# A two-layer decoder trunk on one core: the last expert unit in two transfers, bf16 products at the last waits, the result stored by quarters

## The chip, the core and the metric

One core of a Trainium2 chip runs the whole program. The metric is the device time of one execution in microseconds (us); the median of three runs of the kernel before is 1231.0 us. Engines are named as in the profile: PE is TensorE (PEld its weight loads), DVE is VectorE, ACT is ScalarE, POOL is GpSimd, SP is SyncE, which here issues nearly all transfers (SPq is its queue of them).

## What is computed

The reference runs two decoder layers on 256 tokens of width 1024, all in float32. Each layer has two attention branches that are merged by gates, and then a channel mixer: a dense SwiGLU in layer 0, and in layer 1 eight SwiGLU experts of which each token uses two. The change concerns the end of the expert part alone:

```python
def moe_swiglu(h, router_w, w_gu, w_down):
    logits = jnp.einsum('bsd,de->bse', h, router_w, preferred_element_type=jnp.float32)
    top_v, top_i = lax.top_k(logits, EXPERT_TOPK)
    probs = jax.nn.softmax(top_v, axis=-1)
    ...
    for e in range(N_EXPERTS):
        y = y + gate[..., e:e + 1].astype(h.dtype) * swiglu(h, w_gu[e], w_down[e])
    return y
```

The layer's result is x plus this y, and x is what the kernel stores.

## The kernel before

**Items, pieces, units.** The experts are worked off one after another as items 0 to 7. The tokens of an item are gathered into two or three groups (`groups_of(i)`; item 7 has two). Expert weights come from DRAM in units of 128 rows by 2816 float32 columns (1408 KB), each by one transfer of SP into one of 12 slots, with a semaphore for each slot (`unit_in`). An item takes 24 units: two pieces (c = 0, 1) of 8 units for gate and up, and of 4 for the down product. There are 192 units in all; unit 191 is the last, and lies in slot 11. SP may issue unit n once TensorE has used unit n - 12 (`e_used`).

**The down product.** `down_block` (L1302) multiplies one block of 256 columns of a unit with one slice of the hidden values of a group; a unit holds 11 such blocks (`E_BLOCKS`), and a piece has 11 steps k of four strips s, so 44 blocks. One float32 product stands as two MATMUL records in the trace. Where a unit is used for the first time (group 0, its block 0), `down_unit` waits for the unit's semaphore. Group 0 of item 7 sums into bank 6 of the PSUM (ps6), group 1 into bank 7.

**The last piece.** `down_last` (L1333) does piece 1 of item 7. For k = 0 to 7 it goes through both groups at each k. For k = 8 to 10 it does all of group 0 first (the last block of unit 190, then the 11 blocks of unit 191), signals `y_done`, and then does group 1:

```python
for g in range(n):
    for k in range(apart, KT_D):
        for s in range(STRIPS):
            last = down_block(i, c, k, g, s, g == 0)
    if g == n - 2:
        last.then_inc(y_done, 1)
```

**After the last piece.** ACT scales each group's rows by their gates (`results`, L1722; group 0 after `y_done`, group 1 after `e_used`) and signals `y_out`. PE then spreads the rows back to their tokens (`spread_rows`, L1290, 16 records for each group, group 0 first, each group after its `y_out`) into banks 0 to 3, one bank for each quarter of the 1024 columns. DVE adds the four banks to x in four instructions (`add_rows`, L2143), and signals `rows_added` after the second and the fourth. SP stores x in two halves of 512 columns (L755), each after its signal, and waits for both to land. The programs of ITEMS 8 and up run only where an expert has more tokens than its groups hold, and are skipped here.

**The order of the work** is written out by hand: each engine's program is one list, and each engine does its own in order.

## Time and profile before

| | us |
|---|---|
| median of 3 runs (lowest to highest) | 1231.0 (1230.82 to 1231.1) |
| the profiled execution, span from its first to its last instruction | 1231.4 |
| of it PE busy | 1195.9 |
| DVE busy | 445.9 |
| ACT busy | 381.3 |
| POOL busy | 71.8 |

The profile is of one execution. What it gives of that execution's time is its span, 1231.4 us; that is 0.4 us above the median of the runs. Its part 2 cuts the span into 40 equal slices and shows for each the share of busy time of every engine and of the 16 DMA engines in tenths, TensorE's granted clock in tenths of full speed (2.4 GHz), and what was moved. A timeline shows instructions in order of time, equal neighbours merged, with the idle time of their engine ahead of them and what ended it. The chain that ended last is followed back from the last instruction to what released it. A stretch table gives the engines' busy time, the granted clock and the share of DMA in each stretch of the span.

### The profile page before, as it was taken

The numbers are of one execution on the slowest core, as the hardware profiler recorded it, in microseconds if no ns is written. First come the engines' busy times: TensorE is split into PE (matmuls) and PEld (weight loads), VectorE is DVE, ScalarE is ACT, GpSimd is POOL, SyncE is SP. The second block draws the span as 40 slices with busy tenths as digits, with TensorE's granted clock in tenths as the row PEclk, the third lists the DMA queues.
The fourth block names the chain that finished last, engine by engine and source line by source line (L and its number), as shares of the span: only waits on it lengthen the run. The fifth ranks groups of instructions, "written<-read, shape, count | busy, mean of one in ns | idle before, by whom it ended". The sixth has DMA issues, their size and how long they took to land.

```text
span 1231.4 us, 27855 instructions
## 1 busy us (share of the span) xinstructions
PE 1195.9 (97%) x12520; PEld 802.7 (65%) x12520; DVE 445.9 (36%) x756; ACT 381.3 (31%) x640; POOL 71.8 (6%) x85
## 2 busy tenths in 40 slices
PE   9999999999999999999999999999997999999976
PEld 7877788888889877787566645644553445445533
DVE  4776665644446676665111101210211012101001
ACT  6698846443337598842000000000000000000000
POOL 0520000000001420000000000000000000000000
PEclk9999999999999999999999999999999999999999
DMA  8643544755445643579999999999999999999993
GB/s 277 222 137 104 171 171 140 239 201 175 150 157 190 212 136 103 172 260 419 425 422 423 421 422 420 423 422 422 423 423 420 423 420 423 423 420 423 423 423 144
DMA packets 73775, 376.31 MB, mean 306 GB/s; under 512 B 7370, under 2 KB 11124, under 8 KB 49076
## 3 DMA queue, kind: packets, MB, share of 16 engines
q1 hardware_dynamic: 72416, 371.04, 77.0%
q8 instruction: 101, 1.65, 0.5%
q0 software_dynamic: 864, 2.36, 0.5%
q10 hardware_dynamic: 372, 1.07, 0.2%
q14 instruction: 22, 0.18, 0.0%
HBM read 372.35 MB, written 2.10 MB: 304 GB/s over the span
## 4 chain that ended last, share of the span: by engine, by line
PE 84%; DMA 12%; ACT 2%; SPq 1%; DVE 1%; issue 1%; DVEq 0%; ACTq 0%
PE ps L1274 26%; PE ps L1307 13%; PE ps L780 12%; PE ps L782 12%; PE ps L781 12%; DMA m_unit<-in_experts_dram 8%; DMA s_unit<-in_experts_dram 3%; PE ps L1290 1%; PE ps L912 1%; PE ps L965 1%; SPq L716 1%; PE ps L905 1%; PE ps L901 1%; PE ps L938 1%; ACT w_hi L1420 1%
## 5 line engine op out<-in xcount | busy, mean ns | idle before, releaser
L1274 PE MATMUL ps<-s_unit,eT 128*32 128x352 f32 x3936 | 300.7, 459 | 5.6 <-DMA s_unit<-in_experts_dram 5.6
L1274 PEld LDWEIGHTS ps<-s_unit,eT 128*32 128x32 f32 x3936 | 138.3, 110 | 155.4 <-issue 111.7
L1763 DVE TENSOR_TENSOR w_lo<-raw,w_hi 128x2048 fp32r<-128x2048 f32 (+3 forms) x93 | 197.1, 2125 | 110.9 <-ACT w_hi L1420 110.3
L1420 ACT CAST w_hi<-raw 128x2048 fp32r<-128x2048 f32 (+3 forms) x93 | 165.5, 1783 | 120.1 <-PE ps L782 105.3
L780 PE MATMUL ps<-w_hi,hT_hi 128*128 128x512 f32 (+1 forms) x464 | 179.8, 387 | 1.7 <-DVE w_lo L2039 0.9
L782 PE MATMUL ps<-w_hi,hT_lo 128*128 128x512 f32 (+1 forms) x464 | 176.5, 380 | 0.0
L781 PE MATMUL ps<-w_lo,hT_hi 128*128 128x512 f32 (+1 forms) x464 | 175.9, 379 | 0.0
L1708 ACT ACTIVATE e_act<-ps 128x352 f32<-128x352 f32 x42 | 19.5, 463 | 500.1 <-PE ps L1274 500.1
L1307 PE MATMUL ps<-s_unit,hidT 128*32 128x256 f32 x1936 | 119.0, 383 | 3.7 <-DMA s_unit<-in_experts_dram 3.7
L1274 PE MATMUL ps<-m_unit,eT 128*32 128x352 f32 x1440 | 110.8, 459 | 5.6 <-DMA m_unit<-in_experts_dram 5.5
L2187 DVE TENSOR_TENSOR e_act<-e_act,ps 128x352 f32<-128x352 f32 x42 | 21.2, 504 | 258.0 <-ACT e_act L1708 256.9
L1307 PE MATMUL ps<-m_unit,hidT 128*32 128x256 f32 x1760 | 110.0, 380 | 4.6 <-DMA m_unit<-in_experts_dram 4.5
L780 PEld LDWEIGHTS ps<-w_hi,hT_hi 128*128 128x128 f32 x464 | 87.2, 188 | 16.6 <-DVE w_lo L1763 1.3
L1307 PEld LDWEIGHTS ps<-s_unit,hidT 128*32 128x32 f32 x1936 | 69.4, 111 | 43.8 <-DMA s_unit<-in_experts_dram 6.1
L782 PEld LDWEIGHTS ps<-w_hi,hT_lo 128*128 128x128 f32 x464 | 87.1, 188 | 16.2
L781 PEld LDWEIGHTS ps<-w_lo,hT_hi 128*128 128x128 f32 x464 | 87.3, 188 | 14.6
L1307 PEld LDWEIGHTS ps<-m_unit,hidT 128*32 128x32 f32 x1760 | 65.4, 110 | 46.2 <-issue 5.8
L1274 PEld LDWEIGHTS ps<-m_unit,eT 128*32 128x32 f32 x1440 | 52.4, 110 | 60.8 <-issue 36.6
L2169 DVE STREAM_TRANSPOSE eT<-h_scaled 128x256 f32<-128x256 f32 x18 | 6.7, 419 | 138.0 <-PE ps L1274 138.0
L2365 POOL DMA_INDIRECT h_scaled<-h_rows_dram,rows_next x18 | 17.3, 961 | 512.7 <-DVE mix L2154 509.3
L1722 ACT ACTIVATE h_scaled<-ps,mix 128x256 f32<-128x256 f32 x21 | 8.7, 472 | 116.9 <-PE ps L1307 116.9
L1410 ACT COPY mix<-ps 128x384 f32<-128x384 f32 (+2 forms) x80 | 37.2, 512 | 12.6 <-PE ps L938 10.5
(221 smaller groups left out, 1159.2 us busy)
## 6 DMA issues: line engine op xcount, KB each, us to landing
s_unit<-in_experts_dram SPq DMA_DIRECT2D x128, 1408.0 KB, 30.8
m_unit<-in_experts_dram SPq DMA_DIRECT2D x64, 1408.0 KB
raw<-in_w_in_dram SPq DMA_DIRECT2D x28, 1024.0 KB, 5.4
raw<-in_dense_w_gate_up_dram SPq DMA_DIRECT2D x20, 1024.0 KB, 5.2
raw<-in_dense_w_down_dram SPq DMA_DIRECT2D x9, 1024.0 KB, 4.9
raw<-in_w_out_dram SPq DMA_DIRECT2D x8, 1024.0 KB, 4.9
raw<-in_w_in_dram SPq DMA_DIRECT2D x8, 672.0 KB, 4.6
raw<-in_w_branch_a_dram SPq DMA_DIRECT2D x4, 1024.0 KB, 5.0
```

Source lines behind the costliest of these rows:

```text
L716: sp.dma_start(units[n % SLOTS][:, :], a["experts"][e, place]).then_inc(unit_in[n % SLOTS], 16)
L780: pe.matmul(out_, l_hi, w_hi[q][:, cols], start=first, stop=False, skip_group_check=True)
L781: pe.matmul(out_, l_hi, w_lo[q][:, cols], start=False, stop=False, skip_group_check=True)
L782: return pe.matmul(out_, l_lo, w_hi[q][:, cols], start=False, stop=final, skip_group_check=True)
L1274: last = pe.matmul(ps[2 * g + gu][strip(q), 0:PIECE], eT[:, g, STRIP * b:STRIP * (b + 1)], unit[:, at:at + PIECE], start=b == 0, stop=b == ...
L1307: last = pe.matmul(ps[bank][strip(s), at:at + QUARTER], hidT[c][:, g, STRIP * k:STRIP * (k + 1)], unit[:, blk * QUARTER:(blk + 1) * QUARTE ...
L1410: act.copy(dst, src).then_inc(drained[t_.bank], 1)
L1420: act.copy(w_hi[u % SPLIT][:, 0:SIZE[u]], raw[u % RAW][:, 0:SIZE[u]]).then_inc(hi_ready, 1)
L1708: act.activation(e_act[:, g, :], ps[2 * g][:, 0:PIECE], ACT.Silu).then_inc(e_silu, 1)
L1763: dve.tensor_tensor(w_lo[q][:, 0:m], raw[u % RAW][:, 0:m], w_hi[q][:, 0:m].bitcast(F32), ALU.subtract).then_inc(split, 1)
L2187: dve.tensor_tensor(e_act[:, g, :], e_act[:, g, :], ps[2 * g + 1][:, 0:PIECE], ALU.mult).then_inc(hid_done, 1)
L2365: pool.indirect_dma_start(x_rows[:, g, :], None, h_quarters, bass.IndirectOffsetOnAxis(rows_next[:, g:g + 1], 0)).then_inc(rows_in, 16)
```

## The change

It does four things, all at the end of the program.

1. Unit 191 comes by two transfers: its first 1792 columns (7 blocks, k = 8 and 9) signal the slot's semaphore, its last 1024 (4 blocks, k = 10) signal a new one, `rest_in`.
2. `down_last` goes through both groups at every k, to the end. It waits for `rest_in` ahead of k = 10.
3. Ahead of the first use of unit 191 it puts 8 products of bf16 constants (128 x 256, into bank 5, which item 7 does not use), and ahead of the wait for `rest_in` 4 more. Their results are not read.
4. DVE signals `rows_added` after each of its four adds, and SP stores x in four quarters of 256 columns, each after its signal. The waits of others on `rows_added` count by four for each item in place of two.

```diff
+FILLS = (8, 4)
+LAST_PART = (E_BLOCKS - STRIPS) * QUARTER
...
-                sp.dma_start(units[n % SLOTS][:, :], a["experts"][e, place]).then_inc(unit_in[n % SLOTS], 16)
+                if n < NEXP * PER_ITEM - 1:
+                    sp.dma_start(units[n % SLOTS][:, :], a["experts"][e, place]).then_inc(unit_in[n % SLOTS], 16)
+                    return
+                for cols, landed_ in ((slice(0, LAST_PART), unit_in[n % SLOTS]), (slice(LAST_PART, E_UNIT), rest_in)):
+                    sp.dma_start(units[n % SLOTS][:, cols], a["experts"][e, place, :, cols]).then_inc(landed_, 16)
...
-            for half in range(2):
-                cols = slice(half * 512, (half + 1) * 512)
-                sp.wait_ge(rows_added, last * 2 + (half + 1))
+            for q in range(STRIPS):
+                cols = slice(q * QUARTER, (q + 1) * QUARTER)
+                sp.wait_ge(rows_added, last * STRIPS + (q + 1))
                 sp.dma_start(out[0, :, cols].rearrange("(t p) c -> p t c", p=P), x[:, :, cols]).then_inc(x_out, 16)
...
             def down_last(i, c):
 
                 n = groups_of(i)
-                whole = STRIPS * KT_D // E_BLOCKS * E_BLOCKS - E_BLOCKS
-                apart = whole // STRIPS
-                for k in range(apart):
+                for k in range(KT_D):
+                    if k == KT_D - 1:
+                        for _ in range(FILLS[1]):
+                            pe.matmul(ps[5][:, 0:2 * P], before_, both_, start=True, stop=True)
+                        pe.wait_ge(rest_in, 16)
                     for g in range(n):
                         if k == 0:
                             pe.wait_ge(hidT_set, stage_no(i, c, g))
                         for s in range(STRIPS):
-                            down_block(i, c, k, g, s, g == 0)
-                for g in range(n):
-                    for k in range(apart, KT_D):
-                        for s in range(STRIPS):
+                            if g == 0 and STRIPS * k + s == STRIPS * KT_D - E_BLOCKS:
+                                for _ in range(FILLS[0]):
+                                    pe.matmul(ps[5][:, 0:2 * P], before_, both_, start=True, stop=True)
                             last = down_block(i, c, k, g, s, g == 0)
-                    if g == n - 2:
-                        last.then_inc(y_done, 1)
+                        if k == KT_D - 1 and g == n - 2:
+                            last.then_inc(y_done, 1)
...
-                for half in range(2):
-                    for q in (2 * half, 2 * half + 1):
-                        xs = x[:, :, q * QUARTER:(q + 1) * QUARTER]
-                        last = dve.tensor_tensor(xs, xs, view(q, NT, QUARTER), ALU.add)
-                    last.then_inc(rows_added, 1)
+                for q in range(STRIPS):
+                    xs = x[:, :, q * QUARTER:(q + 1) * QUARTER]
+                    dve.tensor_tensor(xs, xs, view(q, NT, QUARTER), ALU.add).then_inc(rows_added, 1)
```

On PE the rows from the last block of unit 190 on (`s_unit6_72`; `s_unit7_73` is unit 191, ps6 is group 0, ps7 group 1) stand in this order before:

```order
L1307 MATMUL ps6<-s_unit6_72,hidT_1_79 32x256
L1307 MATMUL ps6<-s_unit7_73,hidT_1_79 32x256 [waits unit11_in]
L1307 MATMUL ps6<-s_unit7_73,hidT_1_79 32x256 x10
L1307 MATMUL ps7<-s_unit6_72,hidT_1_79 32x256
L1307 MATMUL ps7<-s_unit7_73,hidT_1_79 32x256 x11
L1290 MATMUL ps0<-h_scaled,spread_76 128x256 [waits y_out,spread_set]
```

There are 23 products between the one wait and the spread, 11 of them for group 0 and ahead of the other 12. In the changed kernel the same place reads:

```order
L1314 MATMUL ps6<-s_unit6_72,hidT_1_79 32x256
L1357 MATMUL ps5<-cst 128x256 x8
L1314 MATMUL ps6<-s_unit7_73,hidT_1_79 32x256 [waits unit11_in]
L1314 MATMUL ps6<-s_unit7_73,hidT_1_79 32x256 x2
L1314 MATMUL ps7<-s_unit6_72,hidT_1_79 32x256
L1314 MATMUL ps7<-s_unit7_73,hidT_1_79 32x256 x3
L1314 MATMUL ps6<-s_unit7_73,hidT_1_79 32x256 x4
L1314 MATMUL ps7<-s_unit7_73,hidT_1_79 32x256 x4
L1349 MATMUL ps5<-cst 128x256 x4
L1314 MATMUL ps6<-s_unit7_73,hidT_1_79 32x256 [waits rest_in]
L1314 MATMUL ps6<-s_unit7_73,hidT_1_79 32x256 x3
L1314 MATMUL ps7<-s_unit7_73,hidT_1_79 32x256 x4
```

Now 15 products stand behind the first wait and 8 behind the second, and group 0 ends 4 products ahead of group 1 in place of 12.

On SP, at the end of the program, the stores of x stand so before:

```order
L755 DMA out_dram<-x_res 128x2x512 [waits rows_added]
L754 REGISTER_ALU
L755 DMA out_dram<-x_res 128x2x512 [waits rows_added]
L346 UNCONDITIONAL_BRANCH [waits x_out]
```

and so in the changed kernel:

```order
L762 DMA out_dram<-x_res 128x2x256 [waits rows_added]
L761 REGISTER_ALU
L762 DMA out_dram<-x_res 128x2x256 [waits rows_added]
L761 REGISTER_ALU
L762 DMA out_dram<-x_res 128x2x256 [waits rows_added]
L761 REGISTER_ALU
L762 DMA out_dram<-x_res 128x2x256 [waits rows_added]
L348 UNCONDITIONAL_BRANCH [waits x_out]
```

Two stores with rows of 512 columns became four with rows of 256, each with a wait of its own. Nothing else on SP moved but the one transfer more for unit 191, right behind its first part.

## Rows read from the trace of the kernel before

**Rows 1.** The page's part 2: clock, DMA share and rate in 40 slices.

```profile
PEclk9999999999999999999999999999999999999999
DMA  8643544755445643579999999999999999999993
GB/s 277 222 137 104 171 171 140 239 201 175 150 157 190 212 136 103 172 260 419 425 422 423 421 422 420 423 422 422 423 423 420 423 420 423 423 420 423 423 423 144
```

**Rows 2.** The chain that ended last, 1195 to 1226 us: start, us, what.

```profile
1182.31 36.10 DMA s_unit<-in_experts_dram
1218.40 0.04 issue
1218.45 4.48 PE ps L1307 x46
1222.92 1.98 PE ps L1290 x32
...
1224.93 0.33 DVE x_res L2143
```

**Rows 3.** Timeline, 1205 to 1232 us: start, us, engine, line [idle before].

```profile
1210.16 2.79 PE L1307 MATMUL ps<-s_unit,hidT 128*32 128x256 f32 x46 [0.43 <-DMA s_unit<-in_experts_dram]
...
1213.53 2.79 PE L1307 MATMUL ps<-s_unit,hidT 128*32 128x256 f32 x46 [0.58 <-DMA s_unit<-in_experts_dram]
...
1218.45 4.48 PE L1307 MATMUL ps<-s_unit,hidT 128*32 128x256 f32 x46 [2.13 <-DMA s_unit<-in_experts_dram]
...
1221.13 0.47 ACT L1722 ACTIVATE h_scaled<-ps,mix 128x256 f32<-128x256 f32 x1 [28.01 <-PE ps L1307]
...
1222.85 2.01 PE L1290 MATMUL ps<-h_scaled,spread 32*128 32x256 f32 x32
1222.98 0.47 ACT L1722 ACTIVATE h_scaled<-ps,mix 128x256 f32<-128x256 f32 x1 [1.37 <-PE ps L1307]
1224.93 2.48 DVE L2143 TENSOR_TENSOR x_res<-x_res,ps 128x512 f32<-128x512 f32 x4 [20.39 <-PE ps L1290]
1226.24 1.59 SPq L755 DMA_DIRECT2D out_dram<-x_res  x2
```

**Rows 4.** Stretch table, busy us (records) of PE, PEld, DVE, ACT, POOL; clock, DMA, GB/s.

```profile
1213.50:1214.50 1.00, 0.97 (x20) 0.63 (x24) 0.00 (x0) 0.00 (x0) 0.00 (x0) 1.00 0.49 197
...
1216.50:1217.50 1.00, 0.00 (x0) 0.00 (x0) 0.00 (x0) 0.00 (x0) 0.00 (x0) 1.00 0.05 23
1217.50:1218.50 1.00, 0.05 (x4) 0.06 (x8) 0.00 (x0) 0.00 (x0) 0.00 (x0) 1.00 0.03 11
1218.50:1218.70 0.20, 0.20 (x7) 0.11 (x10) 0.00 (x0) 0.00 (x0) 0.00 (x0) 0.99 0.00 0
1218.70:1220.00 1.30, 1.30 (x20) 0.66 (x16) 0.00 (x0) 0.00 (x0) 0.00 (x0) 0.50 0.00 0
1220.00:1222.00 2.00, 2.00 (x24) 1.01 (x20) 0.00 (x0) 0.47 (x1) 0.00 (x0) 0.50 0.00 0
...
1222.20:1223.00 0.80, 0.80 (x18) 0.30 (x14) 0.00 (x0) 0.02 (x1) 0.00 (x0) 1.00 0.09 20
```

**Rows 5.** DMA queues, 1211 to 1219 us.

```profile
q8 instruction: 1, 0.02, 0.8%
```

**Rows 6.** Timeline of PE, 1196 to 1220 us and 570 to 573 us.

```profile
1196.68 1.91 PE L1307 MATMUL ps<-m_unit,hidT 128*32 128x256 f32 x26 [0.94 <-DMA m_unit<-in_experts_dram]
1198.52 2.87 PE L1290 MATMUL ps<-h_scaled,spread 32*128 32x256 f32 x48
...
1208.69 1.04 PE L1307 MATMUL ps<-s_unit,hidT 128*32 128x256 f32 x14
...
571.02 1.25 PE L1203 MATMUL ps<-cst 128*128 128x256 bf16 x10
```

**Rows 7.** Groups by shape: operation xcount | busy us, mean ns of one | idle before.

```profile
L1203 PE MATMUL ps<-cst 128*128 128x256 bf16 x10 | 1.3, 272 | 0.0
```

**Rows 8.** DMA in 40 slices of 1226.5 to 1231 us, and its issues (KB, us to landing).

```profile
GB/s 0 0 0 0 0 18 364 382 382 400 364 364 437 346 364 255 492 346 383 437 291 437 437 291 437 364 364 400 346 328 219 0 18 18 18 164 0 0 0 0
DMA packets 545, 1.07 MB, mean 237 GB/s; under 512 B 32, under 2 KB 32, under 8 KB 544
...
out_dram<-x_res SPq DMA_DIRECT2D x2, 512.0 KB, 3.2
```

**Rows 9.** DMA in 40 slices of 324 to 328 us: loads in pieces of 1 KB.

```profile
GB/s 0 0 0 0 41 113 123 133 225 143 113 205 369 348 348 338 277 318 410 338 420 348 246 164 41 41 61 41 31 10 0 0 0 0 0 0 0 0 0 0
DMA packets 544, 0.52 MB, mean 131 GB/s; under 512 B 32, under 2 KB 544, under 8 KB 544
```

**Rows 10.** The stores' line L755: us from issue to landing.

```profile
DMA to landing us min/median/max: 2.9/3.2/3.6
```

More of the change, by code:

```diff
@@ L550, in trunk @@
         unit_in = [sem(f"unit{r}_in") for r in range(SLOTS)]
+        rest_in = sem("rest_in")
         e_used = sem("e_used")
@@ L751, in _ @@
                         load_late(e + k * NEXP, e)
-            for half in range(2):
-                cols = slice(half * 512, (half + 1) * 512)
-                sp.wait_ge(rows_added, last * 2 + (half + 1))
+            for q in range(STRIPS):
+                cols = slice(q * QUARTER, (q + 1) * QUARTER)
+                sp.wait_ge(rows_added, last * STRIPS + (q + 1))
                 sp.dma_start(out[0, :, cols].rearrange("(t p) c -> p t c", p=P), x[:, :, cols]).then_inc(x_out, 16)
-            sp.wait_ge(x_out, 16 * 2)
+            sp.wait_ge(x_out, 16 * STRIPS)
         @block.tensor
@@ L1267, in gate_up_e @@
                                 if i > 1:
-                                    pe.wait_ge(rows_added, 2 * (i - 1))
+                                    pe.wait_ge(rows_added, STRIPS * (i - 1))
                             if c == 0:
@@ L1331, in down_e @@
                             last.then_inc(y_done, 1)
+            before_ = con("earlier").bitcast(BF16)
+            both_ = cst[:, CONST["earlier"][0]:CONST["ones"][1]].bitcast(BF16)
             def down_last(i, c):
                 n = groups_of(i)
-                whole = STRIPS * KT_D // E_BLOCKS * E_BLOCKS - E_BLOCKS
-                apart = whole // STRIPS
-                for k in range(apart):
+                for k in range(KT_D):
[3 more added lines that the diff above has]
+                        pe.wait_ge(rest_in, 16)
                     for g in range(n):
@@ L1386, in _ @@
                     pe.wait_ge(y_out, groups_before(i))
-                    pe.wait_ge(rows_added, i * 2)
+                    pe.wait_ge(rows_added, i * STRIPS)
                     places(i + 1)
```

## The prediction

> **What bounds the kernel now.** I read the page's slices first [rows 1]. From slice 18 (about 550 us) to the end DMA is at nine tenths or more and moves some 422 GB/s: the expert part runs at the rate at which weights arrive, and only the last slice falls off. So nothing in the change can gain before the weights have all come, and only the stretch behind them is open. Next the chain that ended last [rows 2]: it runs through the transfers of the units until 1218.40, then through 46 records of the down product, 32 of the spread, the adds and the stores. The last unit's landing starts everything behind it; from there to the end of the span (1231.4) are 13.0 us.
>
> The timeline shows how PE meets the last three units [rows 3]. It waits for each; unit 189 is there at 1210.16 and unit 190 at 1213.53, 3.37 us later, which is the time in which the slowest DMA engine delivers its share of a unit. Unit 191 comes 4.9 us after unit 190. The stretch table [rows 4] shows that at the end this is one engine's matter: from 1216.5 to 1218.5 DMA is at 0.05 and 0.03, and 1/16 is 0.06. One instruction fetch of 16 KB falls between 1211 and 1219 [rows 5]; I take it that it went through that engine and cost it the 1.5 us more.
>
> Then the clock. The 46 records behind units 189 and 190 take 2.79 us each time, the same 46 behind unit 191 take 4.48 [rows 3]. The table has the reason [rows 4]: PE stood idle for 2.13 us, and from 1218.7 to 1222.0 the granted clock is 0.50, that is 1.2 GHz, and 1.00 again behind that. The half clock costs 4.48 - 2.79 = 1.69 us.
>
> **Part 1: two transfers, new order, fills.** The unit's last DMA engine passes its rows in order. The rest (1024 of 2816 columns) is 0.364 x 3.37 = 1.23 us of its time, so the first part lands 1.23 us before the whole, near 1218.40 - 1.23 = 1217.2, if the fetch hits the first part as now the whole, and earlier if it doesn't. One transfer more costs the queue little; I add 0.1 us to the landing of the rest, 1218.5.
>
> PE ends unit 190's products at 1213.53 + 2.79 = 1216.32. Its next form can start some 0.07 us before the last has ended: the spread starts at 1198.52, where the products ahead of it end at 1198.59 [rows 6]. So the 8 fills start at 1216.25. Ten such products took 1.25 us [rows 6]; one alone lasts 0.27 [rows 7], so one follows the other after (1.25 - 0.27) / 9 = 0.109 us, and 8 take 7 x 0.109 + 0.27 = 1.03, to 1217.28. The first part has landed by then, so 1217.25 is the start of the 15 products that can go. The fills cost nothing, since they fill a wait that would last to 1217.2; had the first part come at once, they would cost the 0.9 us up to there.
>
> 46 records take 2.79 us and 14 take 1.04 [rows 3, 6], so a record takes 1.75 / 32 = 0.055. 30 records: 1.04 + 16 x 0.055 = 1.92, to 1219.17. Four fills from 1219.10: 3 x 0.109 + 0.27 = 0.60, to 1219.70. The rest is long there (1218.5), so these four are pure cost: 0.43 us and some 0.1 for the change of form. From 1219.63 the 8 products of the rest: group 0's 8 records need 1.04 - 6 x 0.055 = 0.71 us at most and 0.44 at least; 0.65 is taken, to 1220.28; ACT follows 0.06 us later (1222.92 to 1222.98 [rows 2, 3]), takes 0.47, and PE's spread can start some 0.1 us behind it, at 1220.92. Group 1's rows are due only at half of the spread, 1 us later, and are there by 1221.4. Before, the spread never waited for ACT, since group 0 was ready long ago; now it waits 0.6 us for it. That is the price of the new order, and I have counted it. From the spread's start to the first add are 2.08 us (1222.85 to 1224.93 [rows 3]): the first add starts at 1223.0 in place of 1224.93. **Gain 1.95 us**, taken as 2.0 with the roundings above all upward. Of it the clock is 1.69; the earlier start (1.2) goes to the four fills (0.5) and the wait for ACT (0.6).
>
> Bounds: if all PE steps follow each other without the 0.1 us allowances, 2.3; if the first part lands only with the whole, at 1218.5, the first add is at 1224.25, a gain of 0.7.
>
> **Part 2: stores by quarters.** Four adds take 2.48 us, so one follows the other after some 0.6, and the first ends 0.7 us behind its start. Before, the first store was issued at 1226.24, 1.31 us after the first add's start, and data moved from 1227.18 (slice 6 of the store page [rows 8]), 0.94 later. Now the first store goes 0.7 us after the add's start, and data move from 1.64 behind it; the other three are issued before the queue has drained, since a quarter moves longer than 0.6. So the queue's rate decides. Before, 1.05 MB moved from 1227.18 to 1230.0 without a gap between the two stores [rows 8], which ended 5.07 us behind the first add's start, with one straggler behind. Pieces are now 1 KB in place of 2. The trace has no store of such pieces, but loads: two of 256 KB ran at 277 to 420 GB/s in their full slices, mean 351 [rows 9], 0.75 us each. Four of these end at 1.64 + 3.0 = 4.64 us. **Gain 0.43 us.** The other bound: with their slow starts those two took 2.5 us together, 1.25 each, and four would end at 1.64 + 5.0 = 6.64, a loss of 1.6. I take the first value, since the second store before showed no slow start [rows 8] and a store behind another has its descriptors made while the one ahead moves. Better than 0.43 is possible by 0.5, if the straggler does not come again.
>
> The Trainium skill ("DMA: Bandwidth & Descriptors", section "Rules for kernel authors") speaks against this part: it wants many small transfers made into one large, and its section "Anatomy of one DMA" fits some 2.0 us and bytes by 436 GB/s for each (on the GpSimd path). Taken end to end, an estimate by that page, four stores would need 10.4 us where two need 6.4, and the sum would be 1232.6. The trace disagrees for two stores in flight: they land after 2.9 and 3.6 us although issued 1.2 us apart [rows 8, 10].
>
> **Part 3: what costs nothing.** Four signals in place of two on DVE for each item, and PE's waits on four times the count: the signals ride on instructions that are there, and DVE has long idle times in the expert part (20 us ahead of the last adds [rows 3]). Without that cover it would be some hundredths of a us for each item.
>
> **Sum.** 2.0 + 0.4 = 2.4 us. The profiled execution would have a span of 1231.4 - 2.4 = 1229.0. The runs lie 0.4 below its span (median 1231.0), so **1228.6 us**. What this measurement can tell from no change is 0.2%, 2.5 us: the border is at 1228.5, and the forecast stands on it.
>
> **Rivals.**
> - *The clock's part does not come (chance 0.14).* The half clock is seen in one profiled execution; the timed runs may not have had it, or the changed kernel's PE may be slowed in spite of the fills, as two short waits of 0.43 and 0.58 us stay [rows 3]. In the first case the gain loses 1.69 us: 1230.3. In the second the half clock would lie on the products and fills from 1218.7 on, and cost 1.4: 1230.0. For it: nothing but that one execution was looked at. Against it: the three runs agree within 0.3 us, and the idle time goes from 2.13 to under 0.2.
> - *Dear stores (0.14).* Pieces of 1 KB at the rate of the loads with their starts [rows 9]: the gain of 0.4 becomes a loss of up to 1.6, so 1228.6 + 2.0 = 1230.6 at most, some 1229.8 halfway.
> - *The split does not do what it says (0.07).* If both parts land together, since descriptors of both are in work on the last engine, or the fetch falls late, PE waits until 1218.5 with the clock kept: 1228.6 + 1.25 = 1229.9.
> - *Slower: each store waits for the one ahead (0.04).* If four stores were worked off one by one at the 2.9 us from issue to landing [rows 10], the last would land 0.7 + 4 x 2.9 = 12.3 us behind the first add's start; before, the last lands 3.6 us behind the fourth add's end at 1224.93 + 2.48 = 1227.41, that is 6.1 behind that start. 6.2 lost and 2.0 gained make 1231.0 + 4.2 = 1235.2. It decides as soon as a store takes over 1.5 us of the queue for itself (0.7 + 0.94 + 4 x 1.5 + 0.4 to land = 8.0, about the 6.1 and the 2.0 gained). Against it stand the two stores without a gap [rows 8].
>
> **How the numbers follow.** My forecast, 1228.0 to 1229.2, has 0.56; 0.05 is left for still faster (the straggler gone and the fetch elsewhere). The forecast's own range is cut by the border a little below its middle, so about 0.38 of the chance lies to the faster side, and with the 0.05 that makes 0.43 for faster by over 0.2%. Slower by over 0.2% is the last rival, 0.04. All else, 0.53, is within 0.2%. The range goes from 1227.8 (forecast with the straggler gone and short changes of form) to 1230.4, which takes in the clock rival, the split that does nothing and most of the dear stores.
>
> **What would show it.** In the changed profile the granted clock stays 1.00 until the spread has ended; two groups of products, 30 and 16 records, the first from about 1217.25 and the second from 1219.6, with no wait for `rest_in`; the spread 0.6 us behind the last product; first add near 1223.0; four stores, the data of 1 MB within 3.0 us. It is wrong if the clock falls again, if PE waits for the first part beyond 1217.5, if 1 MB takes 4 us or more, or if the units before the last land at other times.

## The result and the profile after

The changed kernel takes 1232.8 us (median of 18 runs, 1231.01 to 1234.57) where the kernel before takes 1230.91 on the same chips (18 runs, 1228.82 to 1233.47): a ratio of 1.0015, with a 95% interval from 1.0008 to 1.0022. It is 1.9 us slower: within 0.2% of no change, but with an interval that is clear of 1, and 4.2 above the forecast of 1228.6, outside its range.

The profiled execution of the changed kernel has a span of 1229.9 us and a time of 1231.82. Its timeline of the end, the rows that answer to [rows 3] (start, us, engine, line; idle before):

```profile
1212.77 2.79 PE L1314 MATMUL ps<-s_unit,hidT 128*32 128x256 f32 x46 [0.59 <-DMA s_unit<-in_experts_dram]
...
1215.49 1.05 PE L1357 MATMUL ps<-cst 128*128 128x256 bf16 x8
...
1216.48 1.93 PE L1314 MATMUL ps<-s_unit,hidT 128*32 128x256 f32 x30
...
1218.34 0.61 PE L1349 MATMUL ps<-cst 128*128 128x256 bf16 x4
...
1218.88 1.07 PE L1314 MATMUL ps<-s_unit,hidT 128*32 128x256 f32 x16
1219.64 0.85 ACT L1733 ACTIVATE h_scaled<-ps,mix 128x256 f32<-128x256 f32 x2 [27.43 <-PE ps L1314]
...
1220.26 2.01 PE L1297 MATMUL ps<-h_scaled,spread 32*128 32x256 f32 x32 [0.32 <-ACT h_scaled L1733]
1222.33 2.48 DVE L2153 TENSOR_TENSOR x_res<-x_res,ps 128x512 f32<-128x512 f32 x4 [18.58 <-PE ps L1297]
1223.05 2.31 SPq L762 DMA_DIRECT2D out_dram<-x_res  x4
```

PE runs as forecast: unit 190's products, 8 fills, 30 records, 4 fills, 16 records, a short wait for ACT, the spread. From unit 190's first product to the first add are 1222.33 - 1212.77 = 9.56 us, where the working gave 1223.0 - 1213.53 = 9.47, and the kernel before had 11.40 [rows 3]. The stretch table (busy us of PE, PEld, DVE, ACT, POOL; clock, DMA share, GB/s) shows the full clock where [rows 4] had 0.50:

```profile
1217.00:1218.00 1.00, 1.00 (x23) 0.57 (x18) 0.00 (x0) 0.00 (x0) 0.00 (x0) 1.00 0.01 4
1218.00:1220.00 2.00, 1.95 (x26) 0.73 (x20) 0.00 (x0) 0.36 (x1) 0.00 (x0) 1.00 0.00 0
1220.00:1222.00 2.00, 1.74 (x32) 1.64 (x32) 0.00 (x0) 0.49 (x2) 0.00 (x0) 1.00 0.03 8
```

Behind the first add it is otherwise. The DMA view of 1222 to 1230 us in 40 slices, with its queues (packets, MB, share), for [rows 8]:

```profile
GB/s 0 0 0 82 0 0 0 0 0 31 323 338 333 256 323 307 364 343 312 369 343 338 348 404 348 164 0 0 0 0 10 10 5 26 20 10 0 0 0 0
...
q1 hardware_dynamic: 1088, 1.05, 39.8%
q8 instruction: 2, 0.03, 2.0%
```

And the summary of the stores' line, for [rows 10]:

```profile
DMA to landing us min/median/max: 2.4/2.6/4.6
```

The quarters go through as one stream, 31 to 404 GB/s without a gap from slice 9 to 25. Then one engine alone is at work, up to slice 35: 63 of the 64 landings (one for each of 16 engines and each store) are there by 1227.59, the last comes at 1229.54, 1.95 us later. Of [rows 10] the 3.6 became 4.6 us. From the first add to the end of the span are 7.61 us, where the kernel before had 1231.4 - 1224.93 = 6.47.

So behind unit 190's first product the changed execution is 0.7 us faster: 1.84 won up to the first add, 1.14 lost behind it, and in both the last unit lands late, 4.87 and 4.91 us after that product. The rest of the 1.5 us between the two spans lies ahead of it: the product starts at 1212.77 in place of 1213.53. Over all the profiles below this start varies from 1212.77 to 1214.13, and no part of the change reaches it. The timed runs say slower. What is to be found: whether the execution that I read of the kernel before is a usual one, and what holds the last store.

### The profile page after: what moved, and what is told of

It reads as the page before. It is cut to its first block, busy times and chain, and to the rows that moved or that the text cites. A ratio compares the mean times of both kernels' runs of the same rounds, so it can differ in the third digit from the quotient of the medians.

```text
span 1229.9 us, 27886 instructions
## 1 busy us (share of the span) xinstructions
PE 1195.9 (97%) x12532; PEld 796.7 (65%) x12532; DVE 446.4 (36%) x756; ACT 381.8 (31%) x640; POOL 71.9 (6%) x85
## 3 DMA queue, kind: packets, MB, share of 16 engines
q8 instruction: 101, 1.65, 0.5%
q10 hardware_dynamic: 372, 1.07, 0.2%
## 4 chain that ended last, share of the span: by engine, by line
PE 84%; DMA 12%; ACT 2%; issue 1%; SPq 1%; DVE 1%; DVEq 0%; ACTq 0%
PE ps L1281 26%; PE ps L1314 13%; PE ps L787 12%; PE ps L789 12%; PE ps L788 12%; DMA m_unit<-in_experts_dram 8%; DMA s_unit<-in_experts_dram 3%; PE ps L1297 1%; PE ps L919 1%; PE ps L972 1%; PE ps L912 1%; PE ps L908 1%; PE ps L945 1%; SPq L720 1%; ACT w_hi L1431 1%
## 5 line engine op out<-in xcount | busy, mean ns | idle before, releaser
L1281 PEld LDWEIGHTS ps<-s_unit,eT 128*32 128x32 f32 x3936 | 134.7, 110 | 158.8 <-issue 116.3
L1281 PEld LDWEIGHTS ps<-m_unit,eT 128*32 128x32 f32 x1440 | 49.3, 110 | 63.1 <-issue 40.5
```

Of the source, the lines that this page charges most:

```text
L1281: last = pe.matmul(ps[2 * g + gu][strip(q), 0:PIECE], eT[:, g, STRIP * b:STRIP * (b + 1)], unit[:, at:at + PIECE], start=b == 0, stop=b == ...
```

## The experiments

Two lengths are read from each profile: **P**, from unit 190's first product to the first add, and **Q**, from there to the end of the span. **L** is the landing of the last weights, counted from unit 190's first product; **late** is the time by which the last landing of the stores follows the one before it. Each ratio goes with the runs of the kernel before on the same chip; it is the recorded one and not the quotient of the two medians (those of e11 would give 0.9983). "Late program" is PE's program for items 8 and up, a "read" one more reading of the last item's number ahead of PE's jump over that program. Labels are those of the headings below.

| kernel | time, us | before, us | ratio, 95% interval | L | P | Q | late |
|---|---|---|---|---|---|---|---|
| before, first profile | 1230.91 | | | 4.87 | 11.40 | 6.47 | 0.56 |
| changed | 1232.8 | 1230.91 | 1.0015 (1.0008 to 1.0022) | 4.91 | 9.56 | 7.61 | 1.95 |
| e1 stores only | 1230.84 | 1231.22 | 0.9999 (0.9990 to 1.0008) | 3.83 | 8.67 | 7.25 | 1.46 |
| e2 halves | 1231.11 | 1231.22 | 1.0002 (0.9993 to 1.0011) | 3.36 | 9.55 | 6.47 | 0.57 |
| e3 changed, no late program | 1230.47 | 1231.22 | 0.9992 (0.9983 to 1.0001) | 3.37 | 9.55 | 5.62 | 0.02 |
| e4 before, again | 1230.6 | 1231.22 | 0.9993 (0.9984 to 1.0002) | 3.32 | 8.16 | 6.50 | 0.58 |
| e5 changed, again | 1232.35 | 1231.02 | 1.0010 (1.0001 to 1.0019) | 4.15 | 9.56 | 7.30 | 1.54 |
| e6 halves, no fills | 1230.45 | 1231.02 | 0.9993 (0.9985 to 1.0002) | 3.37 | 7.74 | 7.55 | 1.66 |
| e7 split alone | 1230.01 | 1231.02 | 0.9992 (0.9983 to 1.0001) | 3.79 | 7.78 | 7.77 | 1.86 |
| e8 stores only, no late program | 1228.96 | 1231.02 | 0.9985 (0.9977 to 0.9994) | 3.31 | 8.15 | 5.64 | 0.02 |
| e9 before, no late program | 1230.3 | 1230.77 | 1.0000 (0.9991 to 1.0009) | 3.29 | 8.13 | 5.94 | 0.01 |
| e10 halves, no fills, one read | 1229.14 | 1230.77 | 0.9992 (0.9983 to 1.0001) | 3.47 | 7.73 | 6.38 | 0.48 |
| e11 quarters, no fills, no late program | 1228.69 | 1230.77 | 0.9991 (0.9982 to 1.0000) | 3.36 | 7.74 | 5.62 | 0.03 |
| e12 halves, no fills, two reads | 1230.01 | 1230.77 | 0.9994 (0.9985 to 1.0003) | 3.36 | 7.74 | 6.87 | 0.51 |
| e13 changed, one read | 1232.64 | 1231.48 | 1.0011 (1.0002 to 1.0020) | 3.84 | 9.55 | 7.85 | 1.65 |
| e14 halves, no fills, earlier jump | 1229.96 | 1231.48 | 0.9990 (0.9981 to 0.9999) | 3.54 | 7.74 | 7.81 | 1.91 |
| e15 fills only | 1231.74 | 1231.48 | 0.9999 (0.9990 to 1.0008) | 3.48 | 8.50 | 7.75 | 1.84 |
| e16 split, old order, one read | 1229.02 | 1231.48 | 0.9981 (0.9972 to 0.9990) | 3.40 | 7.38 | 6.48 | 0.19 |

An interval reaches some 1.1 us to either side (e4, where both kernels are the same, gave 0.9993), so what is worth less is read from P and Q, which are surest where several profiles repeat them.

### The parts alone: e1 and e2

e1 is the kernel before with the change's part 4 alone; e2 is the changed kernel with the stores and signals of before. In e1:

```diff
-            for half in range(2):
-                cols = slice(half * 512, (half + 1) * 512)
-                sp.wait_ge(rows_added, last * 2 + (half + 1))
+            for q in range(STRIPS):
+                cols = slice(q * QUARTER, (q + 1) * QUARTER)
+                sp.wait_ge(rows_added, last * STRIPS + (q + 1))
```

> The kernel before with the adds' four signals and the four stores alone. Theory A (the stores cost: the fourth store is still in its queue when a 16 KB instruction fetch comes to one DMA engine, as in the changed kernel's trace, where 63 of 64 landings are in at 1227.6 and the last at 1229.5): slower than before by 1 to 2 us, and its last landing 1 us or more behind the others. Theory B (the stores gain 0.4 us as predicted, and TensorE's part costs): faster than before by 0.2 to 0.5 us.

> The changed kernel with the stores and signals of before (two halves). Theory A: not slower than before; faster by 0.2 us where TensorE keeps its full clock in the kernel before too, by up to 2 us where it falls to half there. Theory B (the fills and the new order cost when the clock does not fall: four fills 0.5 us, the wait for ScalarE 0.6 us): slower than before by 1.5 to 2.3 us, as the whole change was.

Neither can be told from the kernel before by its time; the 1 to 2 us that theory A expected for e1 do not show in its runs. The profiles tell more: with quarters the last landing is late again (1.46), with halves P stays at 9.55 although the last unit landed 1.5 us sooner than in the changed kernel's first profile. So P of the changed kernel does not follow the landing.

### The same kernels again: e4 and e5

Nothing is edited.

> The kernel before, unchanged, for a second trace and as a measure of what two equal kernels differ by. Both theories: ratio 1.000 within 0.0007. If the profile read for the prediction was one of its long executions (its span 1231.4 plus the 1.85 us by which the changed kernel's times exceed its spans is 1233.2, near the top of 18 runs, 1228.8 to 1233.5), this trace's span is nearer 1229, and the stretch behind the last unit is shorter there: by 1.7 us if the clock does not fall, by some 0.5 us in the stores.

> The changed kernel once more, beside the others on one chip. Theory C (both parts cost: TensorE's part 0.9 to 1.4 us in an execution where the last unit comes on time, the stores 0.8 to 1.1): time over before by 1.2 to 2.2 us; from unit 190's first product to the first add 9.55 us again, from the first add to the end 7.2 to 7.7. Rival (the 1.5 thousandths were a matter of the chip and the hour): the same as before within 0.7 us.

The timeline of e4, to be laid beside [rows 3]:

```profile
1213.09 2.79 PE L1307 MATMUL ps<-s_unit,hidT 128*32 128x256 f32 x46 [0.58 <-DMA s_unit<-in_experts_dram]
...
1216.45 2.79 PE L1307 MATMUL ps<-s_unit,hidT 128*32 128x256 f32 x46 [0.57 <-DMA s_unit<-in_experts_dram]
...
1219.17 2.01 PE L1290 MATMUL ps<-h_scaled,spread 32*128 32x256 f32 x32
...
1221.25 2.48 DVE L2143 TENSOR_TENSOR x_res<-x_res,ps 128x512 f32<-128x512 f32 x4 [17.15 <-PE ps L1290]
```

PE waits 0.57 us for unit 191, as for the units before it, and the 46 records take 2.79 us. No idle of 2.13, no 4.48. All traces with the old order, no split and no fills say the same but the first: P is 8.16 (e4), 8.67 (e1, whose unit came 0.5 later), 8.15 (e8), 8.13 (e9). **The execution that the prediction rests on is the odd one.** L was over 4 in 3 of all 18 profiles (4.87, 4.91, 4.15). The changed kernel repeats 9.55 to 9.56 at each L. Behind the first add e4 is not shorter, as was expected: Q is 6.50.

What made L 4.87 stays open. The prediction took it for the instruction fetch of [rows 5]; but a fetch of 16 KB, 1.01 to 1.08 us long, starts within 0.6 us of unit 190's first product in all 18 profiles, also where L is 3.3. If it was the cause, then only where it met the slowest engine, and that the traces do not show.

### The fills: e6, e11 and e15

e6 is e2 without the fills. e15 is the kernel before with the 8 fills alone:

```diff
-FILLS = (8, 4)
+FILLS = (0, 0)
...
+                            if g == 0 and STRIPS * k + s == whole:
+                                for _ in range(8):
+                                    pe.matmul(ps[5][:, 0:2 * P], before_, both_, start=True, stop=True)
```

> The changed kernel with two stores and without any of the 12 bf16 products. Theory C, with the fills as the larger part of TensorE's cost: from unit 190's first product to the first add 7.9 to 8.1 us where the last unit comes on time (9.55 with the fills), 9.0 where it comes late; granted clock 1.00 throughout that stretch in either case, or half behind a long wait. Rival (the new order costs and not the fills): 9 us also where the unit comes on time. First add to end 6.5.

> The kernel before with the 8 bf16 products alone, ahead of unit 191's first use; unit in one transfer, old order, stores by halves. Theory (fills cost what they take beyond the unit's usual idle time of 0.55 us): from unit 190's first product to the first add 8.5 to 8.6 where the last unit lands within 3.4 us of that product (8.15 without fills), the products ahead of the spread at the full clock; time within 0.2% of the kernel before, by +0.35. If the last unit comes as late as in the first profile (4.9 us), 9.7 in place of 11.4. Rival (fills cost nothing): 8.15.

The PE rows of e2, then of e6, then of e15, from the timeline:

```profile
1212.87 2.79 PE L1314 MATMUL ps<-s_unit,hidT 128*32 128x256 f32 x46 [0.58 <-DMA s_unit<-in_experts_dram]
1215.59 1.05 PE L1357 MATMUL ps<-cst 128*128 128x256 bf16 x8
1216.57 1.93 PE L1314 MATMUL ps<-s_unit,hidT 128*32 128x256 f32 x30
1218.43 0.61 PE L1349 MATMUL ps<-cst 128*128 128x256 bf16 x4
1218.97 1.07 PE L1314 MATMUL ps<-s_unit,hidT 128*32 128x256 f32 x16
...
1220.36 2.01 PE L1297 MATMUL ps<-h_scaled,spread 32*128 32x256 f32 x32 [0.32 <-ACT h_scaled L1733]
```

```profile
1213.20 5.37 PE L1314 MATMUL ps<-s_unit,hidT 128*32 128x256 f32 x92 [0.57 <-DMA s_unit<-in_experts_dram]
...
1218.87 2.01 PE L1297 MATMUL ps<-h_scaled,spread 32*128 32x256 f32 x32 [0.29 <-ACT h_scaled L1733]
```

```profile
1213.36 2.79 PE L1307 MATMUL ps<-s_unit,hidT 128*32 128x256 f32 x46 [0.58 <-DMA s_unit<-in_experts_dram]
...
1216.08 1.05 PE L1352 MATMUL ps<-cst 128*128 128x256 bf16 x8
...
1217.06 2.79 PE L1307 MATMUL ps<-s_unit,hidT 128*32 128x256 f32 x46
```

In e6 PE never waits for unit 191: the split without fills has removed that wait, all 92 records are one run, and P is 7.74. With the fills it is 9.55 (e2), so 12 fills cost 1.81 us when the unit is on time. Each of the two values repeats, 9.55 to 9.56 in five profiles and 7.73 to 7.74 in five. The timed runs do not resolve it: e2 and e6 have 1.0002 and 0.9993, e3 and e11, which differ by the same fills, 0.9992 and 0.9991. In the old order 8 fills cost 8.50 - 8.15 = 0.35 beyond the wait that they cover, some 0.2 if e15's slightly later unit (3.48 against 3.31) is allowed for. The expectation for P held in e15; e6 came out below its 7.9 to 8.1, and its rival (9) fell. e6's Q was 7.55 where 6.5 was expected: halves, too, can have the late landing.

### What holds the last store: e3, e8, e9 and e11

PE has a program for items 8 and up, which no item needs with these inputs; at its end PE jumps over it. In e3 (of the changed kernel), e8 (of e1), e9 (of the kernel before) and e11 (of the changed kernel without fills) PE's part of that program is left out, nothing that these inputs use:

```diff
-            pe.wait_ge(items_known, 1)
-            last = pe.value_load(last_item[0:1, 0:1], min_val=NEXP - 1, max_val=ITEMS - 1)
-            with pe.If(last > NEXP - 1):
-                with pe.Fori(NEXP, ITEMS) as i:
...
-                    spread_rows(i)
```

> The changed kernel without TensorE's program for items 8 and up (never run with these inputs), and so without its jump over them at the end and the fetches behind the jump. Theory A: faster than the changed kernel (time before + 1.9 us) by 1 to 2 us, the 64 landings of the stores within 0.3 us of each other for each store. Theory B: as slow as the changed kernel, 1.5 to 2 us over before.

> The kernel before with the four signals and four stores, and without TensorE's program for items 8 and up (never run with these inputs), so without the jump and its fetches. Theory C: from the first add to the end 5.6 us, as in the changed kernel without that program, in place of 6.5 before and 7.25 with the four stores alone; landings of the last store within 0.3 us. Rival (pieces of 1 KB cost by themselves, and the fetch is a bystander): 7 us or more.

> The kernel before without TensorE's program for items 8 and up (never run with these inputs), stores in halves. Theory C: the fetch behind TensorE's jump is what makes the last landing late with halves too (by 0.6 us where it comes behind the second store's data, by 1.7 to 1.9 where it comes ahead of them, as in two of five traces). From the first add to the end 5.9 us (6.5 or 7.6 with the jump), the last landing within 0.1 us of the one before it. Against 5.63 for quarters without the jump that gives the quarters' own gain, 0.3 us. Time under before by 0.6 to 1.5 us. Rival (quarters gain the 0.9 us by themselves): 6.5.

> The changed kernel without the 12 bf16 products and without TensorE's program for items 8 and up (never run with these inputs): what the split, the order and the quarters give with neither of the two costs. Theory C: 7.75 us from unit 190's first product to the first add, 5.62 from there to the end; span about 1.3 us under that of the kernel before in an undisturbed execution (1227.8), time under before by 2.0 us or more. Rival (the gains do not add): as the four stores without that program, 1.8 us under before.

The DMA view of e3, 1223.4 to 1231.4 us in 40 slices, to be laid beside that of the changed kernel above:

```profile
GB/s 0 0 0 0 0 0 0 0 0 77 343 323 358 354 307 364 353 313 338 369 338 343 343 364 302 56 0 0 0 0 0 0 0 0 0 0 0 0 0 0
...
q1 hardware_dynamic: 1088, 1.05, 39.3%
```

The jump itself, from the view of its line in the changed kernel (duration in ns, then its start in us):

```profile
L1395 PEldq COMPARE_BRANCH  x1: 3678/3678/3678, 1221.6 to 1221.6; - x1
```

It takes PE's sequencer 3.68 us. Without it there is no row for the instruction queue q8 in that stretch, and no lone engine behind the stores: late is 0.01 to 0.03 in all four, with halves and quarters. With it q8 has two entries in the stretch; in the changed kernel the first starts at 1222.72 and the second, 16 KB, at 1226.68, 1.41 us long. Behind its end stand 16 pieces of 1 KB, one engine's share of a store; the first five take 0.11 to 0.13 us each, those ahead of the fetch and the later ones 0.05, and the last is done at 1229.10. The Trainium skill says that each DMA engine takes the queue rows that have work for it in turn, switching at the bounds of packets ("DMA: Bandwidth & Descriptors", section "Queues, rings and completion order"). The trace fits it as far as it goes: a transfer of q8 between those of q1, though the trace does not name the engine.

The same can be seen over all 14 profiles with the jump. In the eight with a late landing of 1.46 us or more, 2 to 16 pieces of the stores stand behind the second fetch (16 in all four with quarters). In the other six none does: in the first profile, e2, e4 and e10 the fetch starts at most 0.01 us behind the lone engine's last piece, and in e12 and e16 the last pieces run on beside it at 0.08 us each. So it is in e4 (1221.2 to 1229.2 us), where the 82 in slice 28 is the fetch:

```profile
GB/s 0 0 0 82 0 0 0 0 0 0 0 205 358 379 420 358 317 420 379 379 399 369 399 379 348 103 10 20 82 0 0 0 0 0 0 0 0 0 0 0
...
q8 instruction: 2, 0.03, 1.8%
```

These runs also give the quarters' own worth: Q is 5.62 to 5.64 with quarters (e3, e8, e11) and 5.94 with halves (e9, one profile), 0.3 us. In the timed runs the jump shows in the changed kernel: 1.0015 (1.0008 to 1.0022) with it, 0.9992 (0.9983 to 1.0001) without (e3). It does not show in the kernel before: e9's Q is 0.56 below e4's, but its ratio is 1.0000, where a time 0.6 to 1.5 us lower was expected. With the jump the quarters were late by 1.46 to 1.95 in four of four profiles; the halves by 0.19 to 0.58 in six and by 1.66 to 1.91 in four.

### The time of the jump: e10, e12, e13, e14

If the second fetch goes ahead of the last pieces because of when it comes, the jump's time should decide. e10 and e12 are e6 with one and two reads more of the item's number ahead of the jump, e13 is the changed kernel with one; in e14 (e6 again) the read stands ahead of the spread and the jump comes 0.86 us sooner:

```diff
             last = pe.value_load(last_item[0:1, 0:1], min_val=NEXP - 1, max_val=ITEMS - 1)
+            last = pe.value_load(last_item[0:1, 0:1], min_val=NEXP - 1, max_val=ITEMS - 1)
```

and in e14:

```diff
-            spread_rows(NEXP - 1)
...
             last = pe.value_load(last_item[0:1, 0:1], min_val=NEXP - 1, max_val=ITEMS - 1)
+            spread_rows(NEXP - 1)
```

> The changed kernel with two stores and no fills, and with TensorE reading the number of the last item once more ahead of its jump, so that the jump comes some 0.65 us later (now 0.68 us ahead of the first add; then about at it). Theory C: the first fetch behind the jump (1.1 us behind it) is over by the time the stores' data start (2.2 us behind the first add), the second (4.3 to 5.0 us behind the jump) falls behind their end (5.1): from the first add to the end 5.9 us, and 7.7 from unit 190's first product to the first add; time under before by 1.0 to 1.5 us. Rival (a fetch slows the landing wherever it falls): 6.5 to 7.7 to the end.

> As the kernel with one reading more, with two, the jump some 1.3 us later than now. Theory C: the first fetch now falls on the first store's data (from 1.7 us behind the first add), on one DMA engine, which then ends its two stores up to 1.2 us later: from the first add to the end 6.0 to 7.0 us. If the last landing is in time here as well, the first fetch does no harm and only the one at the stores' end does.

> The changed kernel whole, with one more read of last_item into PE's register ahead of its jump over the programs of items 8 and up, so that the jump is taken later. Theory (the fetch behind the jump goes ahead of the last store's data on one DMA engine, and a later jump puts it behind): from the first add to the end 5.7 to 6.6 us in place of 7.3 to 7.6, the last landing at most 0.7 us behind the one before it; time 1 us below the changed kernel's, about 1231.2 where the kernel before has 1230.9. Rival (four stores are slow at their end wherever the fetch falls): 7.3 or more, the last landing 1.5 us or more behind. The stretch from unit 190's first product to the first add stays 9.55 in both.

> Split unit, new order, no fills, stores by halves, with the read of last_item ahead of the spread, so that PE jumps right behind the spread's last product. Theory (time of the jump decides): the second fetch lies on the second store's data, from the first add to the end 7.0 us or more, as the 7.55 of the kernel without this edit, and the last landing over 1 us behind the one before it. If the fetch comes so early that it is done before the stores' data, 5.9 to 6.2. Rival (chance decides, not the jump's time): any of 6.4 to 7.8, without relation to it. From unit 190's first product to the first add 7.74.

e10 and e12 went the way of the theory (late 0.48 and 0.51 in place of 1.66), though e10's Q of 6.38 is not the 5.9 expected, and in e12 the first fetch now starts 0.6 us ahead of the stores' data and runs 0.9 us into them (Q 6.87). e14 did too (1.91). e13 did not: one read more, and late is 1.65, Q 7.85. Its DMA view, 1222.8 to 1230.8 us:

```profile
GB/s 0 0 0 0 0 82 0 0 154 328 338 338 92 15 20 179 338 317 389 313 338 364 338 348 410 333 277 15 0 0 10 10 10 26 26 0 0 0 0 0
```

The first fetch (82, slice 5) now falls just ahead of the stores' data, a hole of 0.6 us opens in slices 12 to 14, and the lone engine is there in slices 30 to 34 as before. The hole fits SP's second store, whose issue took 1.22 us where the others took 0.40 to 0.43. That second issue is long in every kernel with quarters and the jump (0.64, 0.76 and 0.75 us in the changed kernel, e1 and e5) and 0.39 in the three without the jump. e15, too, jumps at the same distance from the first add as e4 (0.4 to 0.5 us ahead of it) and is late by 1.84 where e4 is by 0.58. **The time of the jump alone does not decide; that theory falls.** A later jump went with a short delay in three of three profiles with halves; with quarters it did not help.

### The split without the rest: e7 and e16

e7 is the kernel before with the unit in two transfers and one wait more, old order, no fills; e16 adds the one read ahead of the jump:

```diff
+                for cols, landed_ in ((slice(0, LAST_PART), unit_in[n % SLOTS]), (slice(LAST_PART, E_UNIT), rest_in)):
+                    sp.dma_start(units[n % SLOTS][:, cols], a["experts"][e, place, :, cols]).then_inc(landed_, 16)
...
+                        if g == 0 and k == KT_D - 1:
+                            pe.wait_ge(rest_in, 16)
```

> The kernel before with nothing but the last unit in two transfers and a wait for the second ahead of k = 10 of group 0; order, signals and stores of before, no fills. Theory C: from unit 190's first product to the first add 7.6 us where the last unit comes on time (8.16 before: the idle 0.57 goes, and ScalarE's work for group 0 lies behind group 1's products), 9.0 where it comes late; first add to end 6.5; time under before by about 0.6 us. Rival (the two transfers land together, or one more transfer delays the whole): 8.2 or more.

> The unit in two transfers, the old order with one wait more for the rest, no fills, stores by halves, and PE's jump later by one read of last_item. Theory: 7.6 to 7.8 us from unit 190's first product to the first add (8.15 in the kernel before), 5.9 to 6.5 from there to the end (7.77 without the later jump); time 0.4 to 1.0 us below the kernel before. Rival (the jump's time decides nothing): 7.0 or more from the first add to the end.

```profile
1213.26 5.38 PE L1313 MATMUL ps<-s_unit,hidT 128*32 128x256 f32 x92 [0.59 <-DMA s_unit<-in_experts_dram]
...
1218.57 2.01 PE L1296 MATMUL ps<-h_scaled,spread 32*128 32x256 f32 x32
```

The timeline of e16 (above) shows one run of 92 records and the spread right behind it, without the 0.29 us wait for ACT of e6: P is 7.38, the least of all, 0.78 below e4's 8.16 and 0.36 below e6's 7.74, which has the new order. In e7 the unit came later (3.79), PE waited 0.17 us for its rest, and P is 7.78. e7's Q missed (7.77, where 6.5 was expected); e16's was as expected, its P lower than the 7.6 to 7.8 expected. **e16 is faster than the kernel before**: 0.9981, the interval (0.9972 to 0.9990) below 1, that is 1.2 to 3.4 us, more than the 0.4 to 1.0 expected. P accounts for 0.8 of it and Q for nothing (6.48 against 6.47 and 6.50), so 0.4 us or more of it is not explained by this profile. e7, the same without the read, cannot be told from the kernel before by its time; of the other kernels only e8 and e14 have intervals below 1.

## Why the prediction was wrong

- **The start of the sum failed.** "It waits for each", idle 2.13 us and 1.69 for the clock, was read right, from an execution that is not like the others. "The runs lie 0.4 below its span" hid it: in every run here a time exceeds its own span by 1.8 to 1.9 us (1231.82 to 1229.9 in the changed kernel), so a span of 1231.4 belongs to a time of about 1233.2, some 2.2 above the median of the runs; two of the 18 runs are as long (1233.23 and 1233.47). That was the warning.
- **"The fills cost nothing, since they fill a wait that would last to 1217.2"** is the step that carried the miss. For a unit that lands at L = 4.9 the length holds: 9.47 forecast, 9.56 measured, and the first part landed at 1216.43, when the 8 fills were all but done. (From 1224.93 to 1223.0 are 1.93 us, where the prediction has 1.95.) Usually L is 3.3 to 3.9 and there is no such wait, and P is 9.55 where the old order has 8.13 to 8.67: **a loss of 0.9 to 1.4 us in place of the gain of 1.95.** From e4's 8.16 the split takes 0.78 (e16, 7.38), the new order adds 0.36 (e6, 7.74) and the fills add 1.81 (e2, 9.55). By an estimate from e4 (8.16 with L 3.32, and as much later as the unit) the old order loses to 9.56 only from L of about 4.7 on, as long as the clock holds; it held behind an idle of 1.07 us (e1) and not behind 2.13.
- **The four fills** were put at 0.43 and 0.1 us and took 0.54 (1218.34 to 1218.88). The wait for ACT was put at 0.6, as the price of the new order; PE idled 0.32 of it in the changed kernel, and the order's whole price is the 0.36 above.
- **Stores by quarters, "Gain 0.43 us":** without the jump it is 0.3, so the rate was read about right. But "if the straggler does not come again" had no price for a worse one: the last landing is 1.46 to 1.95 late in place of 0.56, and Q is 7.25 to 7.85 where the unchanged kernel has 6.47 and 6.50, a loss of 0.8 to 1.4 in these profiles. The data of 1 MB took 5.1 us (1223.97 to 1229.10), past the 4 us that the prediction named as a sign of being wrong. I had not seen that the straggler of [rows 8] goes with PE's jump: the 164 in slice 35 is the fetch, which there starts behind the last piece and in the changed kernel ahead of 16 of them. Quarters are not the only way to it: halves had the late landing in four profiles, among them the kernel before with 8 fills (e15).
- **The rivals.** "The clock's part does not come" is what happened, mis-sized: it took 1.69 off the gain and left the rest, while without the long idle the whole of Part 1 turns into a loss. "Each store waits for the one ahead" fell: four stores issued within 1.9 us landed 2.4 to 4.6 after their issue. The fixed cost for each transfer that the Trainium skill gives for the GpSimd path ("DMA: Bandwidth & Descriptors", section "Anatomy of one DMA"), taken end to end for four, does not hold here: the trace disagrees by these landings. That the estimate from it, 1232.6, came near the measured 1232.8 is luck: it leaves Part 1 at a gain of 2.0, which was a loss, and as it starts from 1228.6 it still holds the gain of 0.4 that it denies (without it, 1233.0). "The split does not do what it says" fell too: in e6 and e16 it removes the wait, in e7 all but 0.17 us of it.
- **The sum again.** P +1.3 (9.56 against the mean of 8.16, 8.67, 8.15 and 8.13) and Q +1.0 (mean of 7.61 and 7.30 against 6.47 and 6.50) make +2.3; measured +1.9. That the two agree so well is no proof: e1 and e2, with one half of it each, should have shown some of this and did not beyond their intervals. Some runs of the kernel before may be like its first profile; how many is not known.

What stays open: what puts the fetch ahead of or behind the last pieces of a store. It starts 4.9 to 7.0 us behind the start of the jump; it isn't the jump's time alone (e13), and quarters have met it each time. Nor need a profile's Q stand for all runs of its kernel: e14 had 7.81 and yet a ratio of 0.9990. How often a last unit comes late in the timed runs was not measured.

## What to carry to other kernels

Before a wait is filled or its clock bought back, look at a second profile of the same kernel, and compare the profiled execution's own time, not its span, with the runs: a wait of 2.1 us was 0.57 in the next. Splitting the last transfer so that the first products can start needs no filler: with the order left as it was it took 0.8 us off P in e16 (0.4 in e7, whose unit came later). A jump over unused code at the end of an engine's program is not free for the transfers beside it; look for the instruction queue in the last microseconds.

## What was not expected of the hardware

- An instruction fetch of 16 KB delays one DMA engine for longer than it lasts. In the changed kernel it takes 1.41 us; the 16 pieces behind it, at the 0.04 us by which the later ones follow each other, would by estimate have been done at 1227.36, and were done at 1229.10. In the eight profiles with the late landing the fetch takes 0.96 to 1.41 us and the last landing comes 1.46 to 1.95 us behind the one before it.
- The landing of the last 1408 KB unit varied between 3.29 and 4.91 us after unit 190's first product in kernels whose loads are the same or differ by one transfer; the products behind an idle of 1.07 us (e1) had the full clock, those behind 2.13 us had half of it [rows 4].
- One issue of a store on SP took 1.22 us in e13, where the others of the same line took 0.40 to 0.43.
